# First shift and scale of a fused layer, computed as columns on TensorE and partly summed on VectorE

### What is the reference?

```python
D_MODEL, SEQ = 1024, 1024
mod = jax.nn.silu(c) @ w_ada + b_ada            # w_ada is (1024, 6144) float32
shift1, scale1, gate1, shift2, scale2, gate2 = jnp.split(mod, 6, axis=-1)
h = rms_norm(x, g_mix) * (1.0 + scale1[:, None, :]) + shift1[:, None, :]
proj = h @ w_in                                 # short convolution's B, C, value; and u
y_conv = rms_norm(short_conv_mixer(b_gate, c_gate, v, conv_w, conv_b), g_conv)
y_ssm = rms_norm(s5_mixer(u, lam_re, lam_im, log_dt, b_re, b_im, c_re, c_im, ...), g_ssm)
x = x + gate1[:, None, :] * (jnp.concatenate([y_conv, y_ssm], -1) @ w_out)
# then a second modulated norm, a shared expert, 64 routed experts (top 6), a final norm
```

### Which lines change?

The loads of `w_ada`'s first 2048 columns are cut by rows and not by columns: load `n` brings rows `2n` and `2n + 1` of each partition's eight, and stands right behind `x`, ahead of the S5 parameters. Rows 0 and 1 are the stationary side of 32 products with one column each; VectorE sums rows 2 to 7, weighted, in `acc0`, and 16 more products with a column of ones finish that sum. VectorE adds the two halves and the bias. On VectorE and ScalarE the modulation of `hT` now stands ahead of the S5 parameters' arithmetic, and on TensorE their transposes (`s5_parameters`) stand inside the projection of `u`, after six of its eight blocks.

```diff
-        ada0 = [at(f"ada0_{n}", (RW, RS + 24 * KIB)[n], [P, KC, D]) for n in range(2)]
+        ada0 = [at(f"ada0_{n}", (RW, RW + 16 * KIB, RS + 24 * KIB, RS + 40 * KIB)[n], [P, 2, 2 * D]) for n in range(4)]
+        acc0 = at("acc0", RW + 32 * KIB, [P, 2 * D])
...
 # SyncE, behind x
+                q.dma_start(bcol[:], ...).then_inc(s_bias0, 16)
+                q.dma_start(mcol[:, 2, :], ...).then_inc(s_bias0, 16)
+            for n in range(4):
+                q.dma_start(ada0[n][:], wada_v[:, 2 * n:2 * n + 2, 0:2 * D]).then_inc(s_ada0[n], 16)
+            q.dma_start(wu[:], win_v[:, :, 3 * D_CONV:D_IN]).then_inc(s_wu, 16)
...
 # (the S5 parameters' loads follow)
-            for n in range(4):
-                h = slice((n % 2) * 512, (n % 2 + 1) * 512)
-                q.dma_start(ada0[n // 2][:, :, h], wada_v[:, :, n * 512:(n + 1) * 512]).then_inc(s_ada0[n], 16)
-            q.dma_start(wu[:], win_v[:, :, 3 * D_CONV:D_IN]).then_inc(s_wu, 16)
...
 # ScalarE: hT[:, 0:3] modulated ahead of the S5 functions, and no copies of rows
-            for n in range(4):
-                act.wait_ge(s_row0, n + 1)
-                a.activation(row0[...], ps[0:1, 4 + n % 2, :], ACT.Copy).then_inc(s_row0e, 1)
...
 # TensorE
-            first_row(0)
-            first_row(1)
-            (transposes of the S5 parameters)
-            first_row(2)
-            first_row(3)
-            (16 products that turn row0 into columns)
+            pe.wait_ge(s_ada0[0], 16)
+            for j in range(2 * KC):
+                a_, f = j // KC, j % KC
+                for k in range(2):
+                    cols = ada0[0][:, k, a_ * D:(a_ + 1) * D].rearrange("c (p f) -> c f p", f=KC)[:, f, :]
+                    mm = t.matmul(ps[:, 6, j:j + 1], cols, sc[:, k:k + 1], start=(k == 0), stop=(k == 1))
+            mm.then_inc(s_adac, 1)
+            pe.wait_ge(s_acc0, 1)
+            for j in range(2 * KC):
+                a_, f = j // KC, j % KC
+                cols = acc0[:, a_ * D:(a_ + 1) * D].rearrange("c (p f) -> c f p", f=KC)[:, f, :]
+                mm = t.matmul(ps[:, 6, 16 + j:17 + j], cols, ones[:, 0:1], start=True, stop=True)
+            mm.then_inc(s_adac, 1)
...
 # TensorE, in the projection of u
+                if j == 5:
+                    s5_parameters()
...
 # VectorE: this, and the modulation of hT[:, 3:8], ahead of the S5 parameters' arithmetic
+            for n in range(1, 4):
+                dve.wait_ge(s_ada0[n], 16)
+                for k in range(2):
+                    if n == 1 and k == 0:
+                        ins = ts(acc0[:], ada0[1][:, 0, :], sc[:, 2:3], None, ALU.mult)
+                    else:
+                        ins = v.scalar_tensor_tensor(acc0[:], ada0[n][:, k, :], sc[:, one(2 * n + k)], acc0[:],
+                                                     ALU.mult, ALU.add)
...
+            step(v.tensor_reduce(mcol[:, 0:2, :].rearrange("p a k -> p (a k)"),
+                                 ps[:, 6, 0:4 * KC].rearrange("p (g j) -> p j g", g=2), AX.X, ALU.add))
+            step(tt(mcol[:, 0:2, :], mcol[:, 0:2, :], bcol[:], ALU.add))
```

More of the change, by code:

```diff
@@ L124, in layer_kernel @@
         wu = at("wu", RW + 55 * KIB, [P, KC, D_SSM])
-        row0 = at("row0", RW + 32 * KIB, [1, 2, D])
         sq = at("sq", RW + 55 * KIB, [P, SEQ])
@@ L288, in layer_kernel @@
         s_ada0 = [sem(f"w_ada_first_then_even_sums{n}") for n in range(4)]
-        s_row0 = sem("first_rows")
-        s_row0e = sem("first_rows_evacuated")
+        s_acc0 = sem("first_sums_by_dve")
+        s_bias0 = sem("first_biases_loaded")
         s_adac = sem("first_columns")
@@ L482, in _ @@
             with nc.allow_non_contiguous_dma(reason="parameters, once"):
+                q.dma_start(bcol[:], b_ada[0:2 * D].rearrange("(a p k) -> p a k", p=P, k=KC)).then_inc(s_bias0, 16)
+                q.dma_start(mcol[:, 2, :], g_mix.rearrange("(p k) -> p k", k=KC)).then_inc(s_bias0, 16)
+            for n in range(4):
+                q.dma_start(ada0[n][:], wada_v[:, 2 * n:2 * n + 2, 0:2 * D]).then_inc(s_ada0[n], 16)
+            q.dma_start(wu[:], win_v[:, :, 3 * D_CONV:D_IN]).then_inc(s_wu, 16)
+            with nc.allow_non_contiguous_dma(reason="parameters, once"):
                 q.dma_start(par[:, 0, :], lam_re).then_inc(s_s5in, 16)
@@ L494, in _ @@
                            .then_inc(s_s5in, 16)
-            for n in range(4):
-                h = slice((n % 2) * 512, (n % 2 + 1) * 512)
-                q.dma_start(ada0[n // 2][:, :, h], wada_v[:, :, n * 512:(n + 1) * 512]).then_inc(s_ada0[n], 16)
-            q.dma_start(wu[:], win_v[:, :, 3 * D_CONV:D_IN]).then_inc(s_wu, 16)
             with nc.allow_non_contiguous_dma(reason="parameters, once"):
-                q.dma_start(bcol[:], b_ada[0:2 * D].rearrange("(a p k) -> p a k", p=P, k=KC)).then_inc(s_small, 16)
-                q.dma_start(mcol[:, 2, :], g_mix.rearrange("(p k) -> p k", k=KC)).then_inc(s_small, 16)
                 for w in range(3):
@@ L510, in _ @@
             bias_rows(0)
-            q.wait_ge(s_adac, 1)
+            q.wait_ge(s_adac, 2)
             w_in_chunk(0)
@@ L671, in _ @@
                              ps[:, n % 4, :].rearrange("p (k c) -> p k c", k=4), ACT.Copy).then_inc(s_xeA, 1)
[L673 to L680, removed]
-            for n in range(4):
-                act.wait_ge(s_row0, n + 1)
-                a.activation(row0[:, n // 2, (n % 2) * 512:(n % 2 + 1) * 512], ps[0:1, 4 + n % 2, :], ACT.Copy)\
-                 .then_inc(s_row0e, 1)
             def store_rows(m):
@@ L697, in _ @@
                              scale=mcol[:, 3, k:k + 1]).then_inc(s_hA, 1)
+            act.wait_ge(s_s5in, 16 * 15)
+            a.activation(dtc[:, 1:2], dtc[:, 0:1], ACT.Exp).then_inc(s_s5a, 1)
+            act.wait_ge(s_s5v, 1)
+            a.activation(par[:, 3, :], par[:, 2, :], ACT.Exp).then_inc(s_s5a, 1)
+            a.activation(par[:, 4, :], par[:, 2, :], ACT.Exp, scale=float(NT)).then_inc(s_s5a, 1)
+            act.wait_ge(s_s5v, 2)
+            a.activation(par[:, 7, :], par[:, 6, :], ACT.Sin).then_inc(s_s5a, 1)
+            a.activation(par[:, 8, :], par[:, 6, :], ACT.Sin, scale=0.5).then_inc(s_s5a, 1)
             for n in range(4):
@@ L897, in _, with s5_parameters @@
                 mm.then_inc(s_xt, 1)
[L900 to L908, removed]
-            pe.wait_ge(s_silc, 1)
-            first_row(0)
-            first_row(1)
[L915 to L923, removed]
+            pe.wait_ge(s_silc, 1)
+            pe.wait_ge(s_ada0[0], 16)
[11 more added lines that the diff above has]
+            mm.then_inc(s_adac, 1)
+            def s5_parameters():
+                pe.wait_ge(s_s5v, 3)
+                for j in range(7):
+                    mm = t.transpose(ps[:, 7, j * G:(j + 1) * G], pdup[:, j, :], ident[0:G, 0:G])
+                mm.then_inc(s_pt, 1)
+                pe.wait_ge(s_cneg, 2)
+                for h in range(2):
+                    for r in range(2):
+                        mm = t.transpose(ps[:, 6, (2 * h + r) * P:(2 * h + r + 1) * P], Cn[:, h, r, :], ident[:])
+                mm.then_inc(s_pt, 1)
             def ada_row(n):
@@ L1284, in _ @@
                               ps[:, n % 4, :].rearrange("p (k c) -> p k c", k=4)).then_inc(s_xeD, 1)
+            dve.wait_ge(s_silc, 1)
+            for n in range(1, 4):
[6 more added lines that the diff above has]
+                                                     ALU.mult, ALU.add)
+                    if (n, k) == (3, 1):
+                        ins.then_inc(s_acc0, 1)
+                    else:
+                        step(ins)
+            dve.wait_ge(s_adac, 2)
+            dve.wait_ge(s_bias0, 32)
+            step(v.tensor_reduce(mcol[:, 0:2, :].rearrange("p a k -> p (a k)"),
+                                 ps[:, 6, 0:4 * KC].rearrange("p (g j) -> p j g", g=2), AX.X, ALU.add))
+            step(tt(mcol[:, 0:2, :], mcol[:, 0:2, :], bcol[:], ALU.add))
+            v.scalar_tensor_tensor(mcol[:, 3, :], mcol[:, 1, :], 1.0, mcol[:, 2, :], ALU.add, ALU.mult)\
+             .then_inc(s_a1, 1)
+            dve.wait_ge(s_a1, 1)
+            dve.wait_ge(s_xeA, 8)
+            dve.wait_ge(s_xeD, 8)
+            for k in range(3, 8):
+                ts(hT[:, k, :], hT[:, k, :], mcol[:, 3, one(k)], mcol[:, 0, one(k)], ALU.mult, ALU.add)\
+                 .then_inc(s_hD, 1)
             R = lambda j: par[:, j, :]
@@ L1365, in add_row @@
                 tt(row[:, n % PER_M, :], row[:, n % PER_M, :], ps[0:1, 6, 0:PIECE], ALU.add).then_inc(s_row, 1)
[L1367 to L1378, removed]
+            dve.wait_ge(s_small, 16 * 9)
             tmp = lambda j: ztmp[:, j, :].rearrange("p (g h) -> p g h", g=G)
@@ L1534, in r_groups @@
                 dve.wait_ge(s_rc, 2)
-                dve.wait_ge(s_small, 16 * 12)
+                dve.wait_ge(s_small, 16 * 10)
                 step(tt(bia[:], sig[:], bc(rb[:].unsqueeze(1), [P, NT, NE]), ALU.add))
@@ L1816, in _ @@
```

(2 more changed lines are left out.)

### What did one profiled run look like?

How to read it: one execution, slowest core, us unless ns; L and a number is a source line. 1 busy time by engine, 2 the same in 40 slices (tenths; PEclk the granted TensorE clock), 3 DMA queues, 4 the chain that set the end, 5 groups by cost and what they waited for, 6 DMA issues and landing times.

```text
span 1566.5 us, 24975 instructions
## 1 busy us (share of the span) xinstructions
PE 1469.4 (94%) x5962; PEld 922.6 (59%) x5964; DVE 1017.7 (65%) x1964; ACT 509.2 (33%) x796; POOL 453.2 (29%) x496
## 2 busy tenths in 40 slices
PE   5898999999989999799999999999999999999970
PEld 3465444445444444477777777777777777777740
DVE  5354466510343355679789798878868888889945
ACT  5101100021311210345354354344434344355522
POOL 0891000000000000134344343434434443344430
PEclk9898999999999999899999999999999999999995
DMA  8532332410342241688889879878676787789928
GB/s 305 162 99 66 121 121 90 165 41 0 121 181 81 95 174 41 238 314 305 272 293 348 291 278 328 317 229 293 229 234 235 290 276 265 279 298 358 343 47 326
DMA packets 115429, 334.80 MB, mean 214 GB/s; under 512 B 27385, under 2 KB 64186, under 8 KB 90178
## 3 DMA queue, kind: packets, MB, share of 16 engines
q1 hardware_dynamic: 89482, 279.30, 47.5%
q0 software_dynamic: 24192, 50.40, 13.4%
q10 hardware_dynamic: 1720, 4.67, 0.8%
HBM read 310.21 MB, written 61.36 MB: 237 GB/s over the span
## 4 chain that ended last, share of the span: by engine, by line
PE 89%; DVE 4%; DMA 2%; issue 2%; ACT 1%; SPq 1%; ACTq 0%; DVEq 0%; POOL 0%; POOLq 0%
PE ps L1217 19%; PE ps L989 15%; PE ps L1201 10%; PE ps L1203 10%; PE ps L1202 9%; PE ps L1066 6%; PE ps L1189 5%; PE ps L1145 3%; PE ps L948 2%; PE ps L905 2%; PE ps L1166 1%; PE ps L1208 1%; PE ps L1126 1%; PE ps L1116 1%; DMA ffn_d<-yo,row_id 1%
## 5 line engine op out<-in xcount | busy, mean ns | idle before, releaser
L1217 PE MATMUL ps<-w2t,hidT 128*128 x664 | 307.0, 605 | 1.6 <-ACT hidT L847 1.6
L1201 PE MATMUL ps<-w_parts,xgh 128*128 (+1 forms) x664 | 293.9, 443 | 7.1 <-DVE xgl L1701 7.1
L1710 DVE TENSOR_TENSOR w_parts<-w_raw,w_parts (+1 forms) x256 | 295.9, 1219 | 1.0 <-issue 0.5
L812 ACT ACTIVATE w_parts<-w_raw (+1 forms) x256 | 249.7, 1046 | 49.7 <-issue 34.7
L1203 PE MATMUL ps<-w_parts,xgl 128*128 (+1 forms) x664 | 261.8, 394 | 0.0
L1202 PE MATMUL ps<-w_parts,xgh 128*128 (+1 forms) x664 | 259.6, 391 | 0.0
L989 PE MATMUL ps<-hT,win 128*128 128x512 f32 x576 | 251.4, 593 | 1.5 <-ACT U L701 0.8
L1911 POOL TENSOR_TENSOR pwt<-pwt 128x1 f32<-128x1 f32 x165 | 83.4, 506 | 446.3 <-DVE slot_id L1642 309.4
L1217 PEld LDWEIGHTS ps<-w2t,hidT 128*128 128x128 f32 x664 | 120.0, 191 | 122.0 <-issue 122.0
L1886 POOL DMA_INDIRECT ffn_d<-yo,row_id x83 | 180.3, 2173 | 22.9 <-issue 22.1
L989 PEld LDWEIGHTS ps<-hT,win 128*128 128x128 f32 x576 | 107.9, 190 | 132.2 <-issue 131.0
(11 more groups left out here) (319 smaller groups left out, 1505.6 us busy)
## 6 DMA issues: line engine op xcount, KB each, us to landing
w_raw<-in_w SPq DMA_DIRECT2D x128, 1024.0 KB, 9.1
w2t<-in_w SPq DMA_DIRECT2D x64, 1024.0 KB, 10.6
wada<-in_w_ada SPq DMA_DIRECT2D x16, 1024.0 KB, 5.3
win<-in_w_in SPq DMA_DIRECT2D x18, 512.0 KB, 6.2
ada<-in_w_ada SPq DMA_DIRECT2D x4, 2048.0 KB, 16.6
ffn<-ffn_d SPq DMA_DIRECT2D x10, 512.0 KB, 8.4
x_tok<-in_x SPq DMA_DIRECT2D x8, 512.0 KB, 6.5
wout<-in_w_out SPq DMA_DIRECT2D x1, 4096.0 KB, 13.0
```

Source lines behind the costliest of these rows:

```text
L812: a.activation(w_parts[:, bass.ds(high_of(e) + n * (W13 // 4), W13 // 4)], raw[:, bass.ds(low_of(e) - W_LO + n * (W13 // 4), W13 // 4)], A ...
L1201: t.matmul(ps[:, b, :], xgh[b][:, k, :], high[:, :, k, :], start=(k == 0), stop=False)
L1217: mm = t.matmul(ps[:, bank + n, :], hidT[b][:, k, :], w[:, bass.ds(third(e) * FK + k, 1), n * 512:(n + 1) * 512], start=(k == 0), stop=(k ...
L1710: tt(w_parts[:, bass.ds(low, W13 // 4)], raw[:, bass.ds(low - W_LO, W13 // 4)], w_parts[:, bass.ds(high_of(e) + n * (W13 // 4), W13 // 4)] ...
```

### How fast was the old version?

| what | value |
|---|---|
| time, median of 3 runs | 1564.79 us (1563.89 to 1566.9) |
| profiled execution, its own time | 1568.32 us |
| its span | 1566.5 us |
| TensorE busy | 1469.4 us (94%) |
| VectorE busy | 1017.7 us (65%) |
| GpSimd busy | 453.2 us (29%) |
| chain that ended last, TensorE's share | 89% |
| VectorE scalar_tensor_tensor, 128x1024 (L1627), mean of one | 1285 ns |

### What did the forecast say?

TensorE was taken to bound the kernel: 17 us won by u's earlier start, 24 us given back by the wait and transposes, in sum +7 us, so 1572 us, 8 times in 10 within 1560 to 1580.

### Did it help?

Change in run time: +0.31%.

The changed kernel took 1571.2 us (median of six runs, 1569.56 to 1572.4) against 1565.48 us (1563.59 to 1567.44) of the kernel before on the same chip: 5.7 us more by the medians. The ratio on record is 1.0031, with a 95% interval from 1.0021 to 1.0041, that is about +4.9 us, from +3.3 to +6.4.

The account below looks back on a forecast made before the run.

Parts of the forecast that it names:

- An earlier start of u: TensorE's projection of u would start near 55 us and not at 71.81, 17 us earlier.
- The last load of `w_ada`: With w_ada behind x, the last of its 8.4 MB would land at about 36 us, at 386 GB/s.
- last two sums of 2048 columns: VectorE's sums after w_ada's last load, before the closing products: 5.1 us.
- Bias and modulation: Last steps before u starts, after the 16 closing products: about 6 us, as before.
- the front: The part before u: w_ada's loads, VectorE's sums, 16 closing products of some 7 us, bias and modulation; 17 us shorter.
- Q beside V: VectorE's Q would overlap GpSimd's V nearly throughout, taking about 38 us and not 24, ending 63 us after u's start.
- The first partials: VectorE's partial sums after Q would take 5.6 us more, ending 68.5 us after u's start.
- A wait of some 22 us: TensorE, at the product wanting the first partials 46 us after u's start, would stand for some 22 us.
- A possible fall of the clock in the wait: TensorE's clock may fall while it waits for the first partials; no size was given.
- The sum of +7 us: Whole kernel: 24 us given back by wait and transposes, against 17 us won at u's start.
- The way to the other side: VectorE and GpSimd hardly slow each other: Q 24 us, wait 8 us, near 1557 us; faster by over 0.2%: chance 0.16.

Follow-up runs that it names:

- both moves: The changed kernel with the S5 transposes after three of u's blocks and the first partials ahead of the parameters' copies on VectorE: 1554.92 us against 1567.13 us before.

### Why was the prediction right, and where its terms were off?

The main cause of the measured outcome is one wait. The change turns the S5 parameters only after six of the eight blocks of the projection of u, so VectorE's Q (eight rounds of products from these parameters) starts late and runs wholly beside GpSimd's V (eight more such rounds); VectorE gets to the first partials, the partial sums of the other modulation rows, only after Q, and TensorE stands still for 21.0 us for them, where it had not waited for these before. That costs more than the 18.8 us by which u starts earlier. Three measurements show it. The kernel before with only the transposes of the S5 parameters and the copies behind them moved to that place took 1585.44 us against 1567.13 us, with a wait of 21.1 us. The changed kernel with the transposes after three blocks took 1560.57 us against 1567.28 us, with a wait of 10.7 us. And with seven of V's eight rounds left out of the changed kernel, Q took 22.5 us instead of 37.6 and the wait was 7.8 us.

The place in u is not the only reason for the late start. VectorE's and ScalarE's arithmetic on these parameters now stands behind the modulation of `hT` and ended at 63.9 us, where it had ended at 36.7; the parameters' loads, now behind those of `w_ada`, had all landed by 44.8 us and held nothing up. So the transposes could not have run before 63.9 us at any place in u, and three blocks (65.72 us) is close to that.

The sum along the chain is as follows, from the two traces (after against before). The start of u moved by -18.8 us. From there to the first partials' product passed 66.76 us instead of 44.76, +22.0 (the wait of 21.0, and the transposes, which now stand in u). From there to the products for the S5 tables passed 18.47 us instead of 15.71, +2.8: two groups of the convolution took 16.20 us at a mean granted clock of 0.85, where they had taken 13.93 at 1.00. The tables' stretch took 14.55 us instead of 16.10, -1.5: its first 32 records took 3.73 us at 1.00, where they had taken 5.27 at a mean of 0.68. That makes +4.4 us, and the output projection indeed began 4.4 us later; the medians of the timed runs differ by 5.7 us, with an interval of about +3.3 to +6.4.

Point by point:

- An earlier start of u, by 17 us to near 55, was forecast; it was 18.8 us, to 53.01. The last load of `w_ada` was put at about 36 us, and VectorE began the sums that wait for it at 35.51. Those last two sums of 2048 columns were put at 5.1 us and took 4.74. Bias and modulation were put at about 6 us as before; they took 4.45 us, and the modulation no longer runs beside V (VectorE's five instructions: 3.71 us, and 5.31 before).
- One thing was left out of the forecast of the front: TensorE's own first 32 products, 15.11 us from 25.81, ended at 40.92, behind VectorE's sums, which ended at 40.25. So TensorE itself and not VectorE held up the closing products. This cost only 0.7 us.
- Q beside V for about 38 us was forecast, and it took 37.6 us. The first partials were put at 5.6 us, as in the kernel before, where they ran beside GpSimd's cosines and sines of 256 elements; they took about 4 us.
- A wait of some 22 us was forecast, and it was 21.0 us. A possible fall of the clock in the wait was named without a price: it fell (a mean of 0.57 over the wait), and the two groups of the convolution behind it took 16.20 us instead of 13.93. That the tables' products, which had run at a mean of 0.68 before, would give 1.5 us back was not foreseen.
- The sum of +7 us was forecast; the medians differ by 5.7 us and the traces sum to 4.4. The mechanism was right, and u's start and the wait each came out about 2 us better than forecast, against +1.3 us of clock and tables that no term held. The way to the other side (VectorE and GpSimd hardly slow each other) did not happen; with most of V left out the wait was 7.8 us, near the 8 us that it named.

On the contention: beside V a round of Q took 4.8 us, and it took 2.4 us with most of V left out; V's first round, with VectorE all but idle, took 3.9 us in the kernel before, and its second, beside Q, 4.8 us in the kernel after (81.47 to 86.25). The longest partial sum measured, with the transposes after three blocks and the first partials ahead of Q, took 2.45 us, where 0.48 us is usual, beside GpSimd instructions of 2.4 us. The rows show that the two engines slow each other, and not by what. If the two took turns completely, one round of each would last 2.4 + 3.9 = 6.3 us; measured were 4.8 us, so a part of the two rounds did overlap.

### What carries over to other kernels?

When a change puts work later "where it fits", follow who consumes its result, in the order of each consumer's own list: here eleven transposes of 1.1 us decided when two other engines started, and the engine that was to gain stood still for 21 us. Before an earlier start is counted as a gain, look at which work ran in the old idle time, and whether two of its engines will now run at the same time and slow each other (here a round of Q took 4.8 us beside V, and 2.4 us with most of V left out). After one wait is removed, look for the next pair that now overlaps: with the transposes after three blocks and the first partials ahead of them the kernel took 1554.92 us, 12.2 us under the kernel before, and yet a wait of 7.1 us had come back from a new overlap.

### What did the runs show of the hardware that was not expected?

The new products did not follow TensorE's granted clock. Their stationary side takes every eighth number of a row (`rearrange("c (p f) -> c f p")`). In the kernel after, the records of the first 32 (L903) came every 0.24 us at a granted clock of 1.00 (up to 29 us) and every 0.24 us at 0.50 (from 30 us), and their recorded weight loads took 0.31 to 0.34 us at both. Two stretches of 3 us show it (length, busy us and records of these products and of their loads; granted clock; DMA share; GB/s):

```profile
25.90:28.90 3.00, 3.00 (x15) 3.00 (x14) 1.00 1.01 421
33.00:36.00 3.00, 3.00 (x14) 3.00 (x14) 0.50 1.06 350
```

The 16 products that turn rows into columns in the kernel before (L938), cut in the same way, on one partition, also left a record every 0.24 us at both clocks:

```profile
58.30:61.30 3.00, 3.00 (x14) 3.00 (x14) 1.00 0.01 3
62.60:65.60 3.00, 3.00 (x14) 3.00 (x14) 0.50 0.00 0
```

The products of u, with an unbroken stationary side and 256 moving columns, did follow the clock: in the kernel before (L948) their records came every 0.43 us at 0.50 and every 0.22 us at 1.00.

```profile
72.00:75.00 3.00, 3.00 (x8) 2.37 (x9) 0.50 1.12 332
82.00:85.00 3.00, 3.00 (x15) 2.65 (x14) 1.00 1.15 295
```

One moving column alone does not give this pace: the eight products that sum `sqsum` over partitions (L1067 in the kernel after) have one column too, but an unbroken stationary side, and at a granted clock of 1.00 their records came every 0.11 us with loads of 0.19 us.

```profile
421.70:423.20 1.50, 1.50 (x15) 1.50 (x15) 1.00 1.02 401
```

The step of eight alone does not give it either: the transposes of `x` (L892 in the kernel after), of 128 columns, read `x` with such a step, and their records came every 0.21 us at 0.50 and every 0.11 us at 1.00.

```profile
18.80:20.30 1.50, 1.50 (x7) 1.50 (x8) 0.50 0.99 415
23.50:25.00 1.50, 1.50 (x16) 1.50 (x16) 1.00 1.03 431
```

What does give it was not shown: no run changed the step or the number of columns by itself. The 96 records of the new products took 15.11 + 7.62 = 22.7 us; at 0.11 us each they would take about 11 us, an estimate from the rows of L1067.

VectorE's partial sum of 128x256 took from 0.48 to 2.45 us, a factor of five: near 0.5 us with GpSimd idle (seven in 3.61 us from 64.06, with both moves) or at instructions of 16 to 64 elements per partition (seven in 3.61 us from 121.53, in the kernel after), and up to 2.45 us beside GpSimd's instructions of 1024 elements per partition (seven in 13.63 us from 137.24, with both moves).
